# Two gates spread by way of memory, a turn that multiplies by inverse roots, and the last norm's weights taken earlier

### What does this kernel compute?

```python
h = modulate(rms_norm(x, norm_ffn1), sh1, sc1)
x = x + 0.5 * g1 * swiglu(h, ffn1_gate, ffn1_up, ffn1_down)
h = modulate(rms_norm(x, norm_mix), sh2, sc2)
x = x + g2 * token_mixing(h, ...)        # sliding-window and latent attention, then w_o
h = modulate(rms_norm(x, norm_ffn2), sh3, sc3)
x = x + 0.5 * g3 * swiglu(h, ffn2_gate, ffn2_up, ffn2_down)
return rms_norm(x, norm_final)
```

### What does the change do?

Gates 2 and 3: the diagonals, the products with ones and the copies out of PSUM go. In their place SP stores both gates into a small tensor in memory (2 x 1024 values, 4 bytes each, since a gate's values lie across partitions), and later loads each of them into all 128 partitions (512 KB each). The store stands before the mixer's table in SP's order, the loads stand between the output weights and the second FFN's chunks, the second of them behind nine of the chunks.

Own norm: instead of scaling x2 and transposing the result, VectorE scales the identity (128 x 128) by the inverse roots, and TensorE multiplies x2's blocks by that diagonal matrix.

Last norm: VectorE multiplies each half of x3 by gfin right after the residual, while ScalarE sums the squares; once the inverse root is there, VectorE scales the first half and ScalarE the second.

```diff
+            def save_gates():
+                sp.wait_ge(gates_ready, 2)
+                sp.dma_start(bass.AP(gate_rows, 0, [[1, P], [D, 2], [P, KC]]), gate_v[:, 1:3, :],
+                             allow_slow_non_contiguous=True).then_inc(gates_saved, 16)
+
+            def load_gate(to, row, landed):
+                sp.dma_start(to[:], bass.AP(gate_rows, D * row, [[0, P], [1, D]])).then_inc(landed, 16)
...
                 if n == W_OWN + OWN_SLOTS:
+                    save_gates()
                     load_mixer_inputs()
...
             sp.dma_start(wo_lo[:], wo_in[:, SPLIT:KC, :]).then_inc(wo_landed, 16)
+            sp.wait_ge(gates_saved, 16)
+            sp.wait_ge(n_lo, NORM_AT[1] + NH2 * KC)
+            load_gate(gate2_b, 0, gate2_landed)
             for n in range(N_SECOND):
                 if n == RAW2_AT_H:
                     sp.wait_ge(q_rotated, 1)
+                    load_gate(gate3_b, 1, gate3_landed)
...
-            def spread_gate(bank, n):
-                pe.wait_ge(gate_diag_done, n + 1)
-                for j in range(2):
-                    mm = pe.matmul(ps[:, bank + j, :], ones, gate_diag[:, 4 * j:4 * j + 4, :].rearrange(
-                        "p c j -> p (c j)"), start=True, stop=True)
-                mm.then_inc(gate_spread, 1)
...
                     scores(u)
-                    if u == 2:
-                        pe.wait_ge(c_tok_done, 2)
-                        spread_gate(6, 0)
                     turn(u - 2)
...
             def turn_normed():
-                pe.wait_ge(xn_done, 1)
+                pe.wait_ge(rstd_diag_done, 1)
...
-                    tr = pe.transpose(ps[:, 4 + k // 2, blk(k % 2)], xn[:, blk(k)], ident)
+                    tr = pe.matmul(ps[:, 4 + k // 2, blk(k % 2)], x2[:, blk(k)], rstd_diag[:], start=True, stop=True)
...
-            spread_gate(0, 1)
             turn_normed()
...
-                copy_gate(gate2_b, 6, 0, gate2_done)
...
             def own_norm():
-                squares(x2, squares2, 1, x2_done, x2_squared)
-                token_deviation(1, x2_summed, x2_std_done)
-                copy_gate(gate3_b, 0, 1, gate3_done)
+                squares(x2, squares2, 1, x2_done)
+                token_deviation(1)
...
+            act.wait_ge(y_scaled, NH2)
+            act.wait_ge(x3_inverted, 1)
+            act.activation(y_out[:, half(1)], y_out[:, half(1)], ACT.Copy, scale=own_rstd[:, 2:3]
+                           ).then_inc(out_ready_act, 1)
...
-                dve.wait_ge(gate_spread, 2)
-                dve.tensor_scalar(xn[:], x2[:], own_rstd[:, 1:2], None, ALU.mult).then_inc(xn_done, 1)
+                dve.tensor_scalar(rstd_diag[:], ident, own_rstd[:, 1:2], None, ALU.mult).then_inc(rstd_diag_done, 1)
...
             def output():
-                residual(x3, gate3_b, x2, y2_ready, x3_done)
-                token_sums(2, x3_squared, x3_summed)
-                token_inverse(2, x3_std_done)
-                for h in range(NH2):
-                    dve.scalar_tensor_tensor(out=y_out[:, half(h)], in0=x3[:, half(h)], scalar=own_rstd[:, 2:3],
-                                             in1=gfin_b[:, half(h)], op0=ALU.mult, op1=ALU.mult
-                                             ).then_inc(out_ready, 1)
+                def scaled(h):
+                    dve.wait_ge(x3_done, h + 1)
+                    dve.tensor_tensor(y_out[:, half(h)], x3[:, half(h)], gfin_b[:, half(h)], ALU.mult
+                                      ).then_inc(y_scaled, 1)
+                residual(x3, gate3_b, x2, y2_ready, x3_done, scaled)
...
+                dve.wait_ge(y_scaled, NH2)
+                dve.tensor_scalar(y_out[:, half(0)], y_out[:, half(0)], own_rstd[:, 2:3], None, ALU.mult
+                                  ).then_inc(out_ready, 1)
```

More of the change, by code:

```diff
@@ L289, in build @@
         x2 = sb("x2", [P, D], F32, sq_at)
-        gate_diag = sb("gate_diag", [P, KC, P], F32, diag_at)
-        xn = sb("xn", [P, D], F32, diag_at)
+        rstd_diag = sb("rstd_diag", [P, P], F32, diag_at)
         sil2 = sb("sil2", [P, 2, HALF], F32, c_at)
@@ L306, in build @@
         ps = ctx.enter_context(nc.psum_tensor("ps", [P, 8, HALF], F32))
+        gate_rows = nc.dram_tensor("gate_rows", [2, D], F32)
         line_row = nc.dram_tensor("line_row", [SWA_HEADS, LINE], F32)
@@ L400, in build @@
         mask_ready = sem("mask_ready")
[L401 to L404, removed]
+        gates_ready = sem("gates_ready")
+        gates_saved = sem("gates_saved")
+        gate2_landed = sem("gate2_landed")
+        gate3_landed = sem("gate3_landed")
         s_ready = sem("s_ready")
@@ L421, in build @@
         x2_done = sem("x2_done")
[L422 to L425, removed]
+        own_squared = sem("own_squared")
+        own_summed = sem("own_summed")
+        own_std_done = sem("own_std_done")
+        rstd_diag_done = sem("rstd_diag_done")
         xn_turned = sem("xn_turned")
@@ L441, in build @@
         x3_done = sem("x3_done")
-        x3_squared = sem("x3_squared")
-        x3_summed = sem("x3_summed")
-        x3_std_done = sem("x3_std_done")
+        y_scaled = sem("y_scaled")
+        x3_inverted = sem("x3_inverted")
         out_ready = sem("out_ready")
+        out_ready_act = sem("out_ready_act")
         out_saved = sem("out_saved")
@@ L698, in _ @@
             for h in range(NH2):
-                sp.wait_ge(out_ready, h + 1)
+                sp.wait_ge(out_ready_act if h else out_ready, 1)
                 sp.dma_start(out[:, half(h)], y_out[:, half(h)]).then_inc(out_saved, 16)
@@ L1128, in values @@
                 if u == 0:
-                    pe.wait_ge(gate2_done, 2)
+                    pe.wait_ge(c_tok_done, 2)
                 if u >= 2:
@@ L1263, in second_ffn @@
             def second_ffn():
-                pe.wait_ge(gate3_done, 2)
                 for c in range(NG):
@@ L1603, in copy_latent @@
                                ).then_inc(c_tok_done, 1)
[L1605 to L1608, removed]
             def exps(u):
@@ L1686, in hi2_part, with squares @@
                 act.activation(w_hi[:, n % SPLIT, :], raw2(n), ACT.Copy).then_inc(hi2_split, 1)
-            def squares(source, scratch, j, ready, signal):
+            def squares(source, scratch, j, ready):
                 for h in range(NH2):
@@ L1692, in squares, with token_deviation @@
                     act.activation(scratch[:, half(h)], source[:, half(h)], ACT.Square,
-                                   accum_out=own_ss[:, j, h:h + 1]).then_inc(signal, 1)
-            def token_deviation(j, ready, signal):
-                act.wait_ge(ready, 1)
+                                   accum_out=own_ss[:, j, h:h + 1]).then_inc(own_squared, 1)
+            def token_deviation(j):
+                act.wait_ge(own_summed, j)
                 act.activation(own_std[:, j:j + 1], own_ss[:, j, 0:1], ACT.Sqrt, bias=eps[:, 0:1],
-                               scale=1.0 / D).then_inc(signal, 1)
+                               scale=1.0 / D).then_inc(own_std_done, 1)
             def own_norm():
-                squares(x2, squares2, 1, x2_done, x2_squared)
-                token_deviation(1, x2_summed, x2_std_done)
-                copy_gate(gate3_b, 0, 1, gate3_done)
+                squares(x2, squares2, 1, x2_done)
+                token_deviation(1)
                 for j in range(2):
@@ L1770, in _ @@
             second_ffn()
-            squares(x3, squares2, 2, x3_done, x3_squared)
-            token_deviation(2, x3_summed, x3_std_done)
+            squares(x3, squares2, 2, x3_done)
+            token_deviation(2)
+            act.wait_ge(y_scaled, NH2)
+            act.wait_ge(x3_inverted, 1)
+            act.activation(y_out[:, half(1)], y_out[:, half(1)], ACT.Copy, scale=own_rstd[:, 2:3]
+                           ).then_inc(out_ready_act, 1)
         @block.vector
@@ L1832, in rest_of_modulation @@
                                                   op0=ALU.add, op1=ALU.mult))
-                    step(dve.tensor_scalar(gate_v[:, s, :], mod[:, c0 + 2 * KC:c0 + 3 * KC], 1.0 if s == 1 else 0.5,
-                                           None, ALU.mult))
+                    dve.tensor_scalar(gate_v[:, s, :], mod[:, c0 + 2 * KC:c0 + 3 * KC], 1.0 if s == 1 else 0.5,
+                                      None, ALU.mult).then_inc(gates_ready, 1)
             def lo_part(n):
@@ L2117, in latent @@
                                          ).then_inc(lat_done, 1)
[L2119 to L2125, removed]
             def queries_and_keys():
@@ L2196, in attention @@
                 latent(1)
-                gate_diagonals(1, 0)
                 maxima(1)
@@ L2203, in attention @@
                     normalise(u - 1)
-                gate_diagonals(2, 1)
                 copy_turned(NU - 2)
@@ L2221, in lo2_part, with residual @@
                                   ALU.subtract).then_inc(lo2_split, 1)
-            def residual(to, gate, source, whole, done):
```

(43 more changed lines are left out.)

### What did one profiled run look like?

How to read it: one execution, slowest core, us unless ns; L and a number is a source line. 1 busy time by engine, 2 the same in 40 slices (tenths; PEclk the granted TensorE clock), 3 DMA queues, 4 the chain that set the end, 5 groups by cost and what they waited for, 6 DMA issues and landing times.

```text
span 952.4 us, 10826 instructions; the slowest of 8 cores (946.4 to 952.4 us)
## 1 busy us (share of the span) xinstructions
PE 914.6 (96%) x4022; PEld 729.4 (77%) x4022; DVE 694.1 (73%) x963; ACT 376.4 (40%) x611; POOL 153.8 (16%) x111
## 2 busy tenths in 40 slices
PE   8797999999999999999999999999998999989996
PEld 3475788888888888888888888888887874668884
DVE  4959678777678676786767867768668877369975
ACT  4332214243241432514324143242345445378873
POOL 0000541021112211222112221122206200000000
PEclk9899999999999999999999999999999999989998
DMA  8980220434241342413414134241123529239992
GB/s 262 325 285 0 67 67 28 105 111 133 88 136 66 110 133 78 158 52 111 133 63 162 63 109 135 62 160 44 45 89 111 177 91 306 89 114 327 331 326 95
DMA packets 35944, 127.33 MB, mean 134 GB/s; under 512 B 4098, under 2 KB 5298, under 8 KB 35380
## 3 DMA queue, kind: packets, MB, share of 16 engines
q1 hardware_dynamic: 35748, 126.11, 40.5%
q0 software_dynamic: 144, 0.52, 0.2%
HBM read 126.09 MB, written 2.11 MB: 135 GB/s over the span
## 4 chain that ended last, share of the span: by engine, by line
PE 87%; DVE 7%; DMA 3%; ACT 2%; issue 1%; SPq 1%; DVEq 0%; ACTq 0%
PE ps L775 24%; PE ps L777 24%; PE ps L776 24%; PE ps L1226 5%; PE ps L1243 2%; DMA w_raw<-wstream_in 2%; PE ps L1163 1%; PE ps L973 1%; PE ps L782 1%; DMA x<-xT_in 1%; DVE tt L1879 1%; DVE w_lo L2220 1%; PE ps L1091 1%; PE ps L1094 1%; DVE mod_raw L1792 1%
## 5 line engine op out<-in xcount | busy, mean ns | idle before, releaser
L1955 DVE SCALAR_TENSOR_TENSOR x<-ps,gate_v,x 128x512 f32<-128x512 f32 x176 | 130.2, 748 | 50.5 <-PE ps L777 49.6
L1341 ACT ACTIVATE op_hi<-s_sums 128x512 fp32r<-128x512 f32 x72 | 44.5, 628 | 207.3 <-PE ps L777 87.0
L775 PE MATMUL ps<-u_lo,op_hi 128*128 128x512 f32 x288 | 112.2, 389 | 0.0
L775 PE MATMUL ps<-h_lo,op_hi 128*128 128x512 f32 x288 | 112.2, 389 | 0.0
L777 PE MATMUL ps<-u_hi,op_hi 128*128 128x512 f32 x288 | 112.1, 389 | 0.0
L776 PE MATMUL ps<-u_hi,op_lo 128*128 128x512 f32 x288 | 112.0, 389 | 0.0
L776 PE MATMUL ps<-h_hi,op_lo 128*128 128x512 f32 x288 | 112.0, 389 | 0.0
L777 PE MATMUL ps<-h_hi,op_hi 128*128 128x512 f32 x288 | 112.0, 389 | 0.0
L1845 DVE TENSOR_TENSOR op_lo<-s_sums,op_hi 128x512 fp32r<-128x512 f32 x72 | 59.2, 831 | 46.5 <-ACT op_hi L1341 46.2
L1845 DVE TENSOR_TENSOR op_lo<-w_raw,op_hi 128x512 fp32r<-128x512 f32 x90 | 72.8, 809 | 20.3 <-ACT op_hi L1341 19.3
L777 PE MATMUL ps<-t_hi,op_hi 128*128 128x512 f32 x216 | 84.0, 389 | 0.0
(11 more groups left out here) (254 smaller groups left out, 1821.5 us busy)
## 6 DMA issues: line engine op xcount, KB each, us to landing
w_raw<-wstream_in SPq DMA_DIRECT2D x91, 512.0 KB, 5.4
raw_h<-wstream_in SPq DMA_DIRECT2D x51, 512.0 KB, 13.1
late_raw<-w_modT_in SPq DMA_DIRECT2D x48, 512.0 KB, 3.5
mod_raw<-w_modT_in SPq DMA_DIRECT2D x24, 512.0 KB, 12.9
x<-xT_in SPq DMA_DIRECT2D x8, 512.0 KB, 11.1
wo_hi<-wo_in SPq DMA_DIRECT2D x1, 3072.0 KB, 14.2
line_dram<-line_row SPq DMA_DIRECT2D x1, 1536.0 KB, 13.7
w_uq<-uq_in SPq DMA_DIRECT2D x1, 1024.0 KB, 8.2
```

The costliest lines, as they stand in the source:

```text
L775: pe.matmul(psum, wh, al, start=start, stop=False, **group)
L1341: act.activation(op_hi[:, m % RING, :], op_source(i, m), ACT.Copy).then_inc(hi_split, 1)
L1955: dve.scalar_tensor_tensor(out=x[:, d, half(h)], in0=ps[:, 4 + n % 4, :], scalar=gate_v[:, 0, d:d + 1], in1=x[:, d, half(h)], op0=ALU.mult ...
```

### What were the times without the change?

| what | value |
|---|---|
| time, median of 3 | 953.63 us (953.55 to 954.27) |
| the profiled execution | 954.21 us |
| span of its slowest core (4) | 952.4 us |
| spans of the 8 cores | 946.4 to 952.4 us |
| TensorE busy | 914.6 us (96%) |
| VectorE busy | 694.1 us (73%) |
| ScalarE busy | 376.4 us (40%) |
| chain that ended last | TensorE 87%, VectorE 7%, DMA 3%, ScalarE 2% |

### Did it help?

New time over old: 1.0062, so slower.

The changed kernel is slower: the ratio of its time to that of the kernel before is 1.0062, 95% interval 1.0048 to 1.0076, which is 5.9 us (4.6 to 7.2).

What follows compares the result with a forecast made beforehand. TensorE was taken to bound the attention at the first spread, and weights the second FFN's end. Savings of 1.77 + 0.55 + 0.65 = 3.0 us led from 953.6 to 950.7 us, range 949.3 to 953.0.

Steps and rivals of the forecast that it cites:

- the strongest way to the other side: Gate store queued before table and mixer's last weights: if 20 us, own projections wait some 5 us, giving 956 us; slower 0.06.
- The first spread off TensorE: In the attention, removing the first gate spread's four TensorE matmuls saves their whole 1.77 us of the chain of waits.
- The turn of the own norm: Before the second FFN, VectorE scales 128 columns instead of 1024, some 0.2 us instead of 0.76; about 0.55 us goes.
- the 0.2 us of the estimate: In the own norm, VectorE's scaling of 128 columns, estimated from the 0.16 us of the one-column reciprocal.
- the turn itself stays eight matmuls: In the own norm, TensorE's turn by product remains eight matmuls of 128 columns.
- The tail: In the last norm, two VectorE multiplies (1.41 us) become side-by-side half-width scalings; the last store issues some 0.65 us sooner.
- The two 512 KB loads and TensorE's longer idle time: Loads queued behind output weights delay nothing; a few low-clock matmuls don't reach the end, since the second FFN ends on weights.

### Why was the prediction wrong?

The forecast was 950.7 us, faster by 3 us; the kernel became slower by 5.9 us.

**The main cause is the store of the two gates.** It writes 8 KB to memory as 2,048 single values of 4 bytes, and takes 21.5 us from issue to landing on core 4 (12.9 to 21.5 us on the eight cores). The table and the mixer's last weight chunks are issued behind it on the same queue: the table lands after 24.8 us instead of 5.0, the chunks after 10.6 instead of 4.3 in the median. The chunk issued 0.37 us ahead of the store is caught as well, with 18.0 us instead of 4.1. The stretch from the table's issue to the output weights' issue grows from 56.07 to 62.20 us (mean of eight cores). Three runs show that it is this store in this place. The store alone added to the kernel before made it slower by 0.65% (interval 0.41 to 0.89%), as much as the whole change. With the same bytes stored in runs of 64 bytes, which land in 3.1 to 4.2 us, the changed kernel was at 0.9985 of the kernel before (0.9968 to 1.0002). With the store of single values moved behind the last transfer of that stage it was at 0.9987 (0.9962 to 1.0012).

By the Trainium skill, page DMA: Bandwidth & Descriptors, section Rules for kernel authors, a last dimension that isn't contiguous becomes one descriptor for each element. The trace agrees: the packets under 512 B between 715 and 760 us went from 321 to 2,369, by 2,048.

**The step that failed.** The sum of the forecast put the store at nothing. The prediction named it only as the strongest way to the other side: if it took 20 us, the own projections would wait some 5 us and the kernel would take 956 us; and slower got a chance of 0.06. The way and its condition were named rightly (21.5 us on core 4), and the wait was 6.1 us in the stretch. What failed is the term of zero: no row priced a transfer of 2,048 pieces, so nothing spoke for a store so short that it could be left out of the sum, or for a chance as low as 0.06. That the 5 us came close is partly luck. They aren't worked out from the 20 us, which less the 8.4 us in which SP issued nothing behind the table would leave 11.6 us; and the 956 us lie under the 959 to 961 us measured.

The gap of 8.4 us also looked like more shelter than it was. First, the chunk issued just ahead of the store landed 18.0 us after its issue on core 4, and ScalarE split it at 738.20 us instead of 734.37. Second, the store outlasts the gap: the chunk behind it was issued 7.3 us late on core 4, and on the six cores where it was issued in time it landed after 10.8 to 18.4 us instead of 3.2 to 3.6. Before, core 4 split that chunk 11.7 us after its issue (the splits run in the order of the issues), so it had some 8 us to spare, and on five of these six cores the landing took longer than the 11.7 us. A late split then holds up the norm as well as its own matmuls, since both stand in one program order.

**The first spread off TensorE, 1.77 us: right.** From the output weights' issue to the own norm's reciprocal the mean fell from 64.19 to 62.40 us, by 1.79 us. On the other chip it is 62.08 and 62.38 us in the two kernels without the spread, 63.98 and 63.57 us in the two that have it, so 1.2 to 1.9 us. No run takes the spread away alone, and that 1.79 stands so near 1.77 is luck: a single core took 64.6 or 62.9 us before and 62.9 or 61.6 us after.

**The turn of the own norm, 0.55 us: mis-sized, worth nothing.** Scaling the identity took 0.29 us instead of 0.76, near enough to the 0.2 us of the estimate. But "the turn itself stays eight matmuls" failed: a product of float32 operands is two instructions where a transpose is one, and the turn goes from 1.09 to 2.05 us at the full clock. TensorE gives back what VectorE saves: with only this changed, 4.06 us instead of 4.02 from the reciprocal to the second FFN's first matmul. In the changed kernel that stretch is 4.38 us in the mean instead of 4.24. The mean over the cores of the changed kernel from the reciprocal to the last gate product is 102.83 us, 102.69 before.

**The tail, 0.65 us: mis-sized, 0.20 us.** The halves are ready sooner as forecast: from the last gate product's start it takes 3.70 us instead of 4.33 on core 4 (948.46 to 952.16, and 945.62 to 949.95). But before, the first half was stored 0.7 us ahead of the second (issues at 949.32 and 949.99 us); now both become ready within 0.3 us, and the second store's issue waits behind the first's. This row of core 4 after, read beside the 951.87 us at which VectorE is done:

```profile
951.90 0.82 SPq L714 DMA_DIRECT2D out<-y_out  x2
```

The second issue starts at 952.38 us, 0.22 us after its half is ready (0.04 us before), and its store lands after 2.3 us instead of 2.0. So 0.2 us go in the issue and 0.3 us in the landing, and core 4 keeps 0.24 us of the 0.63 (6.54 us instead of 6.78). The stretch to the end of the span shortens by 0.20 us in the mean; on the other chip the two kernels with the new tail take 6.54 and 6.55 us, the two with the old one 6.82 and 7.03. This is read from the rows; no run isolates the tail.

**The two 512 KB loads and TensorE's longer idle time: no cost that reaches the end, as forecast.** With the store in short runs or moved away both are in place, and the kernel is at 0.9985 and 0.9987. On core 4 TensorE stood for 3.92 us ahead of the turn instead of 2.62 us, and between 846 and 853 us its granted clock was 0.50, the 1.2 GHz level, as it had been 0.51 between 843 and 850 us before. The longer idle time does cost something on the spot: behind 3.92 us of it the product took 2.43 to 3.75 us and on no core the 2.05 us of the full clock, while behind the 2.15 us with only the turn changed five of the eight cores took 2.05 us. But the second FFN again ended on its weights (16.03 us in one DMA wait, 16.23 before), as the prediction had it.

**What stays open.** The four stretches add up to +4.3 us, the measured difference is 5.9 (4.6 to 7.2). On cores 0 to 5 the spans grow by 4.9 us in the mean (950.7 to 955.6), of which 4.5 are in the stretches and 0.4 ahead of the table's issue, where the store's own issue takes 0.48; what is left of the 5.9 us is not assigned and may lie in which core of an execution is the slowest. The gains, some 2 us by the stretches, show as 1.4 us with the store in runs, and the interval of that ratio still holds 1.

### What carries over to other kernels?

Price a transfer by the pieces that it is made of, not by its bytes alone: here 8 KB in 2,048 pieces of 4 bytes took up to 21.5 us, over four times the 5.0 us of a table of 512 KB, and in 128 pieces of 64 bytes at most 4.2 us. Where such a transfer can't be avoided, place it where nothing is issued behind it for as long as it takes and where nothing just ahead of it is needed soon; the move of one line was worth the whole loss. A path that the forecast names but can't price belongs in its sum or in its range, with more than a chance of 0.06. Before a transpose is replaced by a product that also scales, count TensorE's instructions: in float32 the product was twice as long, which ate the VectorE time that it saved.

### What was not expected of the hardware?

- A store of 2,048 single 4-byte values took 12.9 to 21.5 us with the table and weights behind it, 14.0 to 20.2 us with nothing behind it; 128 runs of 64 bytes took 3.1 to 4.2 us.
- Such a store also slows what was issued less than half a microsecond ahead of it: a weight chunk of 512 KB landed after up to 18.0 us (3.7 to 6.1 us before), a load of 1 MB after up to 15.4 us (5.3 to 5.7 us before). Whether another engine's queue would keep it out of the way was not tried.
- The long store can stall the issuer as well: SP stood for 13.16 us (core 4) and 10.57 us (core 0) at the next issue, but for 2.3 to 3.4 us on the other six. What decides between the two was not tried. The stretch with the store was 61.6 and 62.3 us on those two cores, 60.6 to 64.0 us on the six.
- Eight float32 products of 128x128 by 128x128 took 2.05 us at the full clock, eight float32 transposes of the same size 1.09 us.
